# Two feed-forward layers with their up and gate units first, and six of eleven down units from seven products of block sums

## Chip, cores and metric

The kernel runs on one core of a Trainium2 chip. The metric is the device time of one execution in microseconds; before the change its median over three runs is 840.65 us (839.73 to 840.66). TensorE (PE) does the matrix products, VectorE (DVE) and ScalarE (ACT) the element-wise work, GpSimd (POOL) some of it beside DMAs, SyncE (SP) issues most DMAs.

## What is computed

Two transformer blocks over 256 tokens of width 1024, all in float32. Block one is a feed-forward layer at half weight (FFN1), a mixer of pooling and retention, a second feed-forward layer (FFN2) and a norm; block two is two kinds of attention and a third feed-forward layer (FFN3) with a short convolution. The change is in FFN1 and FFN2:

```python
D_MODEL, SEQ, D_FF = 1024, 256, 2816
def rmsnorm(x, gain):
    xf = x.astype(jnp.float32)
    y = xf * lax.rsqrt(jnp.mean(xf * xf, axis=-1, keepdims=True) + EPS)
    return (y * gain.astype(jnp.float32)).astype(x.dtype)

def swiglu(x, w1, w3, w2):
    return (jax.nn.silu(x @ w1) * (x @ w3)) @ w2

def first_block(x, ...):
    h = x
    h = h + 0.5 * swiglu(rmsnorm(h, ffn1_norm[0]), ffn1_w1[0], ffn1_w3[0], ffn1_w2[0])
    ...  # mixer: h = h + concat(pool_mixer, retention) @ w_out
    h = h + 0.5 * swiglu(rmsnorm(h, ffn2_norm[0]), ffn2_w1[0], ffn2_w3[0], ffn2_w2[0])
    return rmsnorm(h, final_norm)
```

## The kernel before

**Units.** All weights pass through the core once, in 141 units of 128 x 2048 elements (1 MB). SP loads a unit into one of three slots of `raw`; ScalarE copies it, rounded to the fast matmul type fp32r, into `w_hi` (`hi`, `hi_in_loop`); VectorE writes the rest, `raw - w_hi`, into `w_lo` (`lo`, `lo_in_loop`). The data have the same two parts (`xhl`, `hhl`, `mhl`). A product is then three passes on TensorE: high by high, high by low, low by high. A load into a slot waits until the low part of the unit three before is done; a copy waits until TensorE has finished the unit three before. GpSimd takes one and a half low parts at each hand-off between layers (`lo_back`, `lo_whole`).

**A feed-forward layer.** The 2816 hidden columns are 11 blocks (`FI`) of 256. A block has an up unit and a gate unit (`col_unit`: eight chunks of 128 rows by two tiles of 128 columns, moving 512 columns for the high weights, both parts of x at once, and 256 for the low ones) and a down unit (`parted_row_unit`: 128 tokens by 512 columns into four banks of `acc`, 24 passes of 512). TensorE's order in the loop is up, gate, down of the block before. Up and gate products stand in the PSUM tile `wk`, in two banks each; ScalarE copies one half (`a_part`, `b_part`), VectorE adds the other (`a_add`, `b_add`) and multiplies by rstd, ScalarE takes the tanh, VectorE forms the hidden block `h_s`, which is split into `hhl`. The down products accumulate in `acc` over all eleven blocks.

**Hand-off.** The last down unit (`row_unit` with `closes`) ends its banks one after another; VectorE adds each to x (`add_residual`), and TensorE turns x for the next layer: the first half after bank 2 (`turn(closes, 0)`, waits for banks 0 and 1), the second inside `first_unit` at chunk 2 (waits for banks 2 and 3). Ahead of the adds in VectorE's queue stands `lo_first_half` of the next unit, behind which GpSimd's `lo_back` waits.

Every engine runs its own instruction list in the order written; semaphores join them, and nothing reorders.

## Time and profile before

| | |
|---|---|
| median of 3 runs | 840.65 us (839.73, 840.65, 840.66) |
| span of the profiled execution | 837.8 us |
| busy TensorE, VectorE, ScalarE, GpSimd | 99%, 76%, 53%, 11% |
| HBM read | 154.42 MB, 186 GB/s with the writes |
| chain that ended last | 98% TensorE |

The span is the time from the first to the last instruction of one execution; the time of a run has 2.85 us more around it. TensorE's busy time is of pipelined matmuls, so it shows whether the queue is full, not how well the array is used.

### The profile page before, as it was taken

How to read it: one execution, taken by the hardware profiler on the slowest of the kernel's cores; microseconds unless marked ns; L12 is line 12 of the kernel's file. 1: busy time of each engine (PE TensorE's matmuls, PEld its weight loads, DVE VectorE, ACT ScalarE, POOL GpSimd, SP SyncE). 2: the span in 40 equal slices, each digit the busy share in tenths (PEclk: the TensorE clock that was granted, in tenths of full speed). 3: DMA queues.
4: the chain of work that ended last, by engine and by line, in shares of the span. 5: the costliest groups of instructions: out<-in, count | busy, mean ns of one | idle time of the engine just before them, and what ended most of it. 6: DMA issues, size and time to landing. Idle time of an engine off the chain costs nothing.

```text
span 837.8 us, 13770 instructions
## 1 busy us (share of the span) xinstructions
PE 828.7 (99%) x5313; PEld 731.7 (87%) x5315; DVE 639.9 (76%) x791; ACT 447.6 (53%) x564; POOL 88.1 (11%) x93
## 2 busy tenths in 40 slices
PE   8999999999999999999999999999999999999996
PEld 6888888888988888888888899999998988888895
DVE  5786766667967587676667779897775898998897
ACT  6555444546324554544444756784425655665664
POOL 2000000004450300000000326000003000000001
PEclk9999999999999999999999999999999999999999
DMA  8876566564854467656656585567446455466541
GB/s 242 317 240 210 184 196 205 167 201 159 243 158 144 151 206 259 239 180 197 204 194 169 132 220 156 132 172 223 159 154 198 141 201 201 150 200 212 189 175 51
DMA packets 119970, 157.73 MB, mean 188 GB/s; under 512 B 4429, under 2 KB 104173, under 8 KB 119805
## 3 DMA queue, kind: packets, MB, share of 16 engines
q1 hardware_dynamic: 117292, 150.56, 56.9%
q0 software_dynamic: 1392, 5.34, 1.9%
q10 hardware_dynamic: 1248, 1.32, 0.5%
q8 instruction: 26, 0.43, 0.2%
q14 instruction: 12, 0.09, 0.0%
HBM read 154.42 MB, written 1.07 MB: 186 GB/s over the span
## 4 chain that ended last, share of the span: by engine, by line
PE 98%; DMA 1%; POOL 0%; ACTq 0%; DVE 0%; issue 0%; POOLq 0%; DVEq 0%
PE wk L1722 30%; PE acc L1844 20%; PE wk L1691 18%; PE wk L1730 16%; PE acc L1821 7%; PE wk L2171 1%; PE acc L2135 1%; PE acc L1738 1%; DMA x<-in_x 1%; PE acc L1691 1%; PE acc L2150 1%; PE wk L2233 1%; PE wk L2235 0%; PE acc L1857 0%; PE acc L2196 0%; PE wk L2031 0%
## 5 line engine op out<-in xcount | busy, mean ns | idle before, releaser
L1722 PE MATMUL wk<-xhl,w_hi 128*128 128x512 f32 x1104 | 268.9, 391 | 0.0
L1040 DVE TENSOR_TENSOR w_lo<-raw,w_hi 128x2048 fp32r<-128x2048 f32 x83 | 190.0, 2289 | 63.9 <-ACT w_hi L493 62.8
L1722 PEld LDWEIGHTS wk<-xhl,w_hi 128*128 128x128 f32 x1104 | 202.5, 188 | 38.9 <-issue 0.2
L493 ACT ACTIVATE w_hi<-raw 128x2048 fp32r<-128x2048 f32 x83 | 158.0, 1904 | 0.0
L1730 PEld LDWEIGHTS wk<-xhl,w_lo 128*128 128x128 f32 x1104 | 145.5, 191 | 8.0
L1730 PE MATMUL wk<-xhl,w_lo 128*128 128x256 f32 x1104 | 147.9, 282 | 0.0
L486 ACT ACTIVATE w_hi<-raw 128x2048 fp32r<-128x2048 f32 x55 | 104.6, 1910 | 51.6 <-PE wk L1691 29.9
L1023 DVE TENSOR_TENSOR w_lo<-raw,w_hi 128x2048 fp32r<-128x2048 f32 x48 | 110.2, 2300 | 21.3 <-ACT w_hi L486 21.1
L1844 PE MATMUL acc<-w_hi,hhl 128*128 128x512 f32 x480 | 119.4, 391 | 0.0
L1691 PE MATMUL wk<-xhl,w_hi 128*128 128x256 f32 x608 | 108.6, 286 | 0.0
L1844 PEld LDWEIGHTS acc<-w_hi,hhl 128*128 128x128 f32 x480 | 88.2, 188 | 17.1
L1691 PEld LDWEIGHTS wk<-xhl,w_hi 128*128 128x128 f32 x608 | 92.5, 191 | 1.0 <-issue 0.3
L1691 PE MATMUL wk<-xhl,w_lo 128*128 128x256 f32 x304 | 81.0, 283 | 0.0
L1844 PE MATMUL acc<-w_lo,hhl 128*128 128x512 f32 x240 | 59.3, 389 | 0.0
L1691 PEld LDWEIGHTS wk<-xhl,w_lo 128*128 128x128 f32 x304 | 56.1, 191 | 0.0
L1844 PEld LDWEIGHTS acc<-w_lo,hhl 128*128 128x128 f32 x240 | 45.0, 188 | 9.4
L867 POOL TENSOR_TENSOR w_lo<-raw,w_hi 128x1024 fp32r<-128x1024 f32 x4 | 9.6, 2394 | 385.3 <-DVE w_lo L1030 385.3
L556 ACT ACTIVATE hhl<-work 128x512 fp32r<-128x512 f32 x20 | 12.7, 633 | 56.4 <-PE acc L1844 45.9
L782 ACT ACTIVATE work<-work,conv 128x256 f32<-128x256 f32 x44 | 24.1, 595 | 33.3 <-DVE work L1594 30.1
L541 ACT ACTIVATE work<-wk 128x512 f32<-128x512 f32 x22 | 13.1, 596 | 53.3 <-PE wk L1730 53.2
L1603 DVE SCALAR_TENSOR_TENSOR work<-work,conv 128x255 f32<-128x255 f32 (+1 forms) x88 | 37.5, 479 | 1.8 <-ACT work L782 1.8
L550 ACT ACTIVATE work<-work 128x512 f32<-128x512 f32 x22 | 13.9, 632 | 40.3 <-DVE work L1116 40.3
(267 smaller groups left out, 965.6 us busy)
## 6 DMA issues: line engine op xcount, KB each, us to landing
raw<-in_ffn_w SPq DMA_DIRECT2D x65, 1024.0 KB, 5.4
raw<-in_w_in SPq DMA_DIRECT2D x24, 1024.0 KB, 6.8
raw<-in_w_ffn_in SPq DMA_DIRECT2D x22, 1024.0 KB, 5.1
raw<-in_w_ffn_out SPq DMA_DIRECT2D x11, 1024.0 KB, 4.9
raw<-in_w_out SPq DMA_DIRECT2D x8, 1024.0 KB, 4.9
arena<-bias_scratch POOLq DMA_DIRECT2D x4, 512.0 KB, 6.6
raw<-in_w_in SPq DMA_DIRECT2D x4, 512.0 KB, 7.1
raw<-in_cmp_w_k SPq DMA_DIRECT2D x2, 1024.0 KB, 5.5
```

Of the source, the lines that this page charges most:

```text
L486: nc.scalar.activation(w_hi[:, u % SLOTS], raw[:, u % SLOTS], ACT.Copy).then_inc(hi_done, 1)
L493: nc.scalar.activation(w_hi[:, s], raw[:, s], ACT.Copy).then_inc(hi_done, 1)
L550: nc.scalar.activation(t_s, a_s, ACT.Tanh, scale=0.5).then_inc(tanh_out, 1)
L782: nc.scalar.activation(k_n(dst, 2)[:, t], k_n(src, 2)[:, t], ACT.Identity, scale=conv[:, 2, bass.ds(f, 1)], bias=conv[:, 3, bass.ds(f, 1)]) \
L1023: nc.vector.tensor_tensor(w_lo[:, s], raw[:, s], w_hi[:, s].bitcast(F32), ALU.subtract) \
L1040: nc.vector.tensor_tensor(w_lo[:, s], raw[:, s], w_hi[:, s].bitcast(F32), ALU.subtract) \
L1603: nc.vector.scalar_tensor_tensor(out=new, in0=tile[:, 0:T - back], scalar=conv[:, 2 - back, bass.ds(f, 1)], in1=new, op0=ALU.mult, op1=ALU ...
L1691: mm = nc.tensor.matmul(dst, w, v, start=start and n == 0, stop=stop and n == len(pairs) - 1, skip_group_check=True)
L1722: mm = nc.tensor.matmul(bank, wh[:, c, cols], xhl[:, c].rearrange("p n t -> p (n t)"), start=c == 0, stop=False, skip_group_check=True)
L1730: mm = nc.tensor.matmul(bank[:, 0:T], wl[:, c, cols], xh[:, c], start=False, stop=c == DC - 1, skip_group_check=True)
L1821: mm = nc.tensor.matmul(acc[:, b], w, v[:, c, cols], start=opens and c == 0 and n == 0, stop=end and n == 2, skip_group_check=True)
L1844: mm = nc.tensor.matmul(acc[:, b], hhl[:, c, side, rows], w[:, c, cols], start=opens and n == 0 and c == 0, stop=False, skip_group_check=True)
```

## The change

In FFN1 and FFN2 the order on all engines is: blocks 0 and 1 as before with the down unit of block 0, then the up and gate units of blocks 2 to 10, then the other ten down units, `PAIRS` giving their blocks and `PLAN` their kind. The hidden blocks that wait are kept in `h_held`, 54 KiB a partition that lie over the arena.

A down unit is 2 x 2 blocks: tokens in two halves of 128, its 256 rows in two halves, its 1024 columns in two halves of 512. A folded unit (`PLAN` 1) forms seven products of sums of blocks, instead of eight of blocks, in the manner of Strassen and Winograd. VectorE makes the sums of the hidden blocks (`hidden_sums`) and of the weights (`sums_first`, `sums_second`); four of the seven weight items are such sums, and are split like the rest. The products accumulate over the six folded units in seven PSUM banks: the four of `wk`, which the up and gate units no longer need, and three of `acc`. At the end ScalarE, VectorE (`fold_corners`) and GpSimd (`corner`) add the four of `wk` to x, before the usual adds. Weight blocks lie in a ring of 12 blocks of 512, which replaces three slots of 2048 (`ws` keeps the slots aligned with the ring).

The gate half is no longer multiplied by rstd; the output rows are scaled by it instead (`scale_t`). The tables of the mixer are loaded from ScalarE's queue near the end of FFN1, not from GpSimd's at the start; the bias and gain loads start when FFN2's fourth late down unit is done; the small gate weights load near the end of FFN2. Several semaphores are merged. FFN3's work is as before.

```diff
+FB, RING = 512, 12
+ITEMS, PLAIN_ITEMS = 7, 4
+PLAN = (0, 1, 1, 0, 1, 1, 0, 1, 1, 0)
+A_S1, A_S2, A_S3, A_S4, A_12, A_22, A_11 = range(ITEMS)
+PRODUCTS = ((A_12, 0), (A_S4, 2), (A_11, 4), (A_S3, 5), (A_S1, 6), (A_S2, 7), (A_22, 1))
+PAIRS = (1, 4, 5, 2, 6, 7, 3, 8, 9, 10)
...
 # SP
+                if u is not None and sums_before(u):
+                    sp.wait_ge(w_sums, sums_before(u))
                 sp.dma_start(k_n(raw[:, slot], k), src).then_inc(raw_in[slot], 16)
...
 # ScalarE
+                def blocks_hi(q):
+                    u, blocks = down_unit(base, q), ITEMS - 4 if PLAN[q] else PLAIN_ITEMS
+                    act.wait_ge(raw_in[u % SLOTS], raw_count(u))
+                    ring_free(ring_place(q) + blocks - 1)
...
+                def sums_hi_part(q, j):
+                    k = folds_before(q)
+                    act.wait_ge(w_sums, 2 * (FOLDED * f + k) + j + 1)
+                    ring_free(ring_place(q) + 4 + 2 * j)
...
+                for q in range(1, DOWN - 1):
+                    blocks_hi(q)
+                    if PLAN[q]:
+                        sums_hi_part(q, 0)
+                        sums_hi_part(q, 1)
+                    if q == DOWN - 3 and f == 0:
+                        act.wait_ge(unit_done, down_unit(base, q - 2) + 1)
+                        act.dma_start(table, a["c_table"]).then_inc(tables_in, 16)
+                        act.dma_start(pool_ws, a["pool_w"][0].rearrange("g k n -> k g n")).then_inc(tables_in, 16)
...
 # GpSimd
+            def corner(f):
+                pool.wait_ge(corner_copied, 3 * f + 2)
+                step(nc.gpsimd.tensor_tensor(x_bank(3), x_bank(3), copy_5, ALU.add))
+                pool.wait_ge(corner_copied, 3 * f + 3)
+                nc.gpsimd.tensor_tensor(x_bank(3), x_bank(3), copy_3, ALU.add).then_inc(corner_added, 1)
...
             lo_back(U_MIX, 1)
+            corner(0)
             lo_whole(U_MIX + 1)
...
 # VectorE
+            def fold_corners(f, base):
+                done = (ITEMS - 1) * (FOLDED * (f + 1) - 1)
+                dve.wait_ge(product_done, done + 3)
+                dve.wait_ge(corner_copied, 3 * f + 1)
+                step(nc.vector.scalar_tensor_tensor(out=x_bank(0), in0=product_bank(4), scalar=scale_t[:, 0:1], in1=x_bank(0),
+                                                    op0=ALU.mult, op1=ALU.add))
+                dve.wait_ge(product_done, done + 6)
+                step(nc.vector.tensor_tensor(sum_2, product_bank(7), copy_1, ALU.add))
+                nc.vector.tensor_tensor(sum_3, product_bank(5), sum_2, ALU.add).then_inc(summed_3, 1)
...
+                step(nc.vector.scalar_tensor_tensor(out=x_bank(1), in0=sum_3, scalar=scale_t[:, 1:2], in1=x_bank(1),
+                                                    op0=ALU.mult, op1=ALU.add))
...
+                step(nc.vector.tensor_tensor(sum_4, product_bank(6), sum_2, ALU.add))
+                step(nc.vector.scalar_tensor_tensor(out=x_bank(2), in0=sum_4, scalar=scale_t[:, 0:1], in1=x_bank(2),
+                                                    op0=ALU.mult, op1=ALU.add))
...
+                def sums_first(q):
...
+                    nc.vector.tensor_tensor(k_n(weight_sums[k % 2][:, 0:2 * FB], 2), bcast(b12, 2),
+                                            k_n(raw[:, u % SLOTS, FB:3 * FB], 2), ALU.subtract).then_inc(w_sums, 1)
+                def sums_second(q):
...
+                    step(nc.vector.tensor_tensor(t2, b22, t1, ALU.subtract))
+                    nc.vector.tensor_tensor(t4, b21, t2, ALU.subtract).then_inc(w_sums, 1)
...
+                def hidden_sums(i):
+                    s1, s2, s3, s4, a12, a22, a11, a21 = (h_all[:, n * P:(n + 1) * P] for n in range(8))
+                    dve.wait_ge(h_out, i + (n0 + 1))
+                    nc.vector.tensor_tensor(s3, a21, a11, ALU.subtract)
+                    step(nc.vector.tensor_tensor(s1, a21, a22, ALU.add))
+                    step(nc.vector.tensor_tensor(s2, s1, a11, ALU.subtract))
+                    nc.vector.tensor_tensor(s4, a12, s2, ALU.subtract).then_inc(h_sums, 1)
...
-                    nc.vector.tensor_tensor(k_n(b_s, 2), k_n(b_s, 2), bcast(rstd_b[:], 2), ALU.mult) \
-                        .then_inc(b_out, 1)
...
+                for i in range(1, FI):
                     a_add(i)
                     a_part(i)
+                    if i < FI - 1:
+                        lo(base + 2 * i + 3)
+                    else:
+                        blocks_lo(0)
+                    h_part(i)
+                    b_add(i)
+                    h_mult(i)
+                    if IS_FOLDED[i]:
+                        hidden_sums(i)
+                    if i < FI - 1:
+                        lo(base + 2 * i + 4)
+                    else:
+                        sums_first(folds[0])
+                        sums_second(folds[0])
                     h_lo(i)
+                for q in range(1, DOWN - 1):
+                    blocks_lo(q)
+                    if PLAN[q]:
+                        if q != folds[0]:
+                            sums_second(q)
+                        sums_lo_part(q, 0)
+                        if q != folds[-1]:
+                            sums_first(folds[folds.index(q) + 1])
+                        sums_lo_part(q, 1)
                 lo(base + 3 * FI - 1)
+                fold_corners(f, base)
                 lo_first_half(base + 3 * FI)
...
 # TensorE
+                def folded_unit(q):
...
+                    for item, (part_a, bank) in enumerate(PRODUCTS):
+                        if item == 0:
+                            pe.wait_ge(lo_done, u + 1)
+                            pe.wait_ge(hl_out, n0 + PAIRS[q] + 1)
+                        elif item == 3:
+                            pe.wait_ge(sums_lo, 2 * k + 1)
+                        elif item == 5:
+                            pe.wait_ge(sums_lo, 2 * k + 2)
...
+                        mm = passes(product_bank(bank), ((ah, bh), (ah, bl), (al, bh)), opens and bank > 3, False)
+                        mm.then_inc(product_done if item < ITEMS - 1 else unit_done, 1)
...
+                    for i in range(2, FI):
+                        pe.wait_ge(a_sum, n0 + i)
+                        wide_unit(base + 2 * i + 1, [wk[:, t] for t in range(2)])
+                        pe.wait_ge(b_sum, n0 + i)
+                        wide_unit(base + 2 * i + 2, [wk[:, 2 + t] for t in range(2)])
+                    for q in range(DOWN - 1):
+                        folded_unit(q) if PLAN[q] else plain_unit(q)
+                    pe.wait_ge(lo_done, base + 3 * FI)
+                    pe.wait_ge(hl_out, n0 + FI)
+                    row_unit(ws(base + 3 * FI - 1), hhl, 0, closes=n_next)
```

## Rows read from the trace of the kernel before

**Rows 1.** Head of the page: span; busy time of each engine.

```profile
span 837.8 us, 13770 instructions
...
PE 828.7 (99%) x5313; PEld 731.7 (87%) x5315; DVE 639.9 (76%) x791; ACT 447.6 (53%) x564; POOL 88.1 (11%) x93
```

**Rows 2.** The page's chain that ended last, by engine.

```profile
PE 98%; DMA 1%; POOL 0%; ACTq 0%; DVE 0%; issue 0%; POOLq 0%; DVEq 0%
```

**Rows 3.** Chain in order of time, one loop trip of FFN1: start, us, what.

```profile
110.60 3.65 PE wk L1722 x16
114.26 1.91 PE wk L1730 x16
116.17 5.47 PE acc L1844 x24
```

**Rows 4.** Windows of one loop trip: length, PE, PEld, DVE, ACT, POOL busy.

```profile
106.56:123.14 16.58, 16.58 (x90) 14.35 (x89) 11.36 (x10) 7.88 (x8) 0.00 (x0) 1.00 0.59 190
```

**Rows 5.** Groups on VectorE, shapes apart: xcount, busy us, mean ns, idle.

```profile
L1040 DVE TENSOR_TENSOR w_lo<-raw,w_hi 128x2048 fp32r<-128x2048 f32 x83 | 190.0, 2289 | 63.9 <-ACT w_hi L493 62.8
...
L1030 DVE TENSOR_TENSOR w_lo<-raw,w_hi 128x1024 fp32r<-128x1024 f32 x4 | 4.9, 1226 | 4.2 <-ACT w_hi L486 4.2
...
L1677 DVE SCALAR_TENSOR_TENSOR arena<-x,last_r,arena 128x512 f32<-128x512 f32 x2 | 1.5, 748 | 0.5 <-POOL last_r L1006 0.5
...
L1447 DVE TENSOR_TENSOR sq<-sq 128x128 f32<-128x128 f32 x1 | 0.3, 293 | 0.0
```

**Rows 6.** Groups on ScalarE, shapes apart.

```profile
L493 ACT ACTIVATE w_hi<-raw 128x2048 fp32r<-128x2048 f32 x83 | 158.0, 1904 | 0.0
...
L556 ACT ACTIVATE hhl<-work 128x512 fp32r<-128x512 f32 x20 | 12.7, 633 | 56.4 <-PE acc L1844 45.9 <-DVE work L1136 10.5
```

**Rows 7.** Timeline of that trip: start us, us, engine, instruction.

```profile
110.64 0.60 ACT L541 ACTIVATE work<-wk 128x512 f32<-128x512 f32 x1 [3.10 <-PE wk L1730]
111.27 0.69 DVE L1111 TENSOR_TENSOR work<-wk,work 128x512 f32<-128x512 f32 x1 [1.41 <-ACT work L541]
...
118.00 0.68 DVE L1129 SCALAR_TENSOR_TENSOR work<-work 128x512 f32<-128x512 f32 x1
118.60 0.68 DVE L1132 TENSOR_TENSOR work<-work,rstd_b 128x512 f32<-128x512 f32 x1
```

**Rows 8.** Timeline of the hand-off from FFN1 to the mixer.

```profile
187.08 0.69 DVE L1140 TENSOR_TENSOR mhl<-work,mhl 128x512 fp32r<-128x512 f32 x1 [0.70 <-ACT mhl L556]
...
187.92 0.47 PE L1821 MATMUL acc<-w_hi,mhl 128*128 128x512 f32 x1
...
190.25 2.39 POOL L867 TENSOR_TENSOR w_lo<-raw,w_hi 128x1024 fp32r<-128x1024 f32 x1 [166.06 <-DVE w_lo L1030]
...
192.12 1.03 PE L1738 MATMUL acc<-cst,x 128*128 128x128 f32 x8
...
195.79 1.04 PE L1738 MATMUL acc<-cst,x 128*128 128x128 f32 x8
```

**Rows 9.** Groups on GpSimd, shapes apart.

```profile
L911 POOL TENSOR_TENSOR arena<-arena 128x512 f32<-128x512 f32 x4 | 13.1, 3267 | 15.0 <-DVE arena L1230 15.0
...
L996 POOL TENSOR_TENSOR arena<-x,arena 128x512 f32<-128x512 f32 x1 | 1.3, 1307 | 182.8 <-DVE x L1667 182.8
```

**Rows 10.** Timeline with GpSimd beside VectorE in the mixer.

```profile
205.97 2.29 DVE L1023 TENSOR_TENSOR w_lo<-raw,w_hi 128x2048 fp32r<-128x2048 f32 x1
...
206.20 3.23 POOL L911 TENSOR_TENSOR arena<-arena 128x512 f32<-128x512 f32 x1 [8.79 <-DVE arena L1230]
```

**Rows 11.** DMA issues: KB each, median us from issue to landing.

```profile
raw<-in_ffn_w SPq DMA_DIRECT2D x65, 1024.0 KB, 5.4
```

**Rows 12.** Timeline of the opening: four loads issued on the ScalarE queue.

```profile
1.39 2.01 ACTq L477 DMA_DIRECT2D x<-in_x  x4
```

**Rows 13.** Windows at the end of the span, columns as in Rows 4.

```profile
833.00:835.00 2.00, 0.00 (x0) 0.00 (x0) 1.05 (x2) 1.39 (x3) 0.59 (x1) 1.00 0.41 153
835.00:838.00 3.00, 0.00 (x0) 0.00 (x0) 0.00 (x0) 0.00 (x0) 0.00 (x0) 0.61 0.66 248
```

More of the change, by code:

```diff
@@ L113, with ws, down_unit, folds_before @@
 T_COS, T_SIN, T_DEC, T_RC, T_COLS = 0, 256, 512, 512 + HR * DEC, 512 + HR * DEC + 4 * T
+def ws(u):
+    return (u - (u >= U_FFN1 + 3 * FI - 1) - (u >= U_FFN2 + 3 * FI - 1)) % SLOTS
+def down_unit(base, q):
+    return base + 2 * FI + 1 + q
+def folds_before(q):
+    return sum(PLAN[:q])
+def ring_place(q):
+    places = [ITEMS if folded else PLAIN_ITEMS for folded in PLAN]
+    return -sum(places) % 4 + sum(places[:q])
+def ring_block(base, q, n):
+    return (4 * ws(base + 2 * FI + 1) + ring_place(q) + n) % RING
+def ring_parts(base, q, n, count):
+    b = ring_block(base, q, n)
+    fit = min(count, RING - b)
+    return ((b, 0, fit),) if fit == count else ((b, 0, fit), (0, fit, count - fit))
+def sums_before(u):
+    for f, base in enumerate((U_FFN1, U_FFN2)):
+        q = u - SLOTS - down_unit(base, 0)
+        if 0 <= q < DOWN and PLAN[q]:
+            return 2 * (FOLDED * f + folds_before(q) + 1)
+    return 0
 def bucket_runs():
@@ L185, in build @@
         nr = sb("nr", [P, 3, 8])
-        a_s, b_s, t_s, h_s = (work[:, n] for n in range(4))
-        part = work[:, 4]
+        a_s, b_s, t_s, part = (work[:, n] for n in range(4))
+        h_all = work[:, 4:6].rearrange("p a n -> p (a n)")
+        h_s = work[:, 5]
+        copy_1, sum_2, sum_3, sum_4 = (work[:, n] for n in (4, 2, 3, 4))
+        scale_t = sb("scale_t", [P, 2])
         wide_low = work[:, 0]
@@ L1963, in ffn, with wide_unit @@
[L1963 to L1965 removed]
+                def wide_unit(u, banks):
+                    pe.wait_ge(hi_done, u + 1)
+                    for t in range(2):
+                        split_high(ws(u), t, banks[t])
+                    pe.wait_ge(lo_done, u + 1)
+                    for t in range(2):
+                        mm = split_low(ws(u), t, banks[t])
+                    mm.then_inc(unit_done, 1)
@@ new lines, in plain_unit @@
+                def plain_unit(q):
+                    u, both = down_unit(base, q), h_both(f, PAIRS[q])
+                    pe.wait_ge(hi_done, u + 1)
+                    pe.wait_ge(hl_out, n0 + PAIRS[q] + 1)
+                    for side, w in ((0, ring_hi), (1, ring_hi), (0, ring_lo)):
+                        if w is ring_lo:
+                            pe.wait_ge(lo_done, u + 1)
+                        for bank in range(BANKS):
+                            half, tt = divmod(bank, 2)
+                            for c in range(2):
+                                b = ring_block(base, q, 2 * c + half)
+                                mm = nc.tensor.matmul(acc[:, bank], both[:, c, side, tt * P:(tt + 1) * P],
+                                                      w[:, b * FB:(b + 1) * FB], start=False, stop=False,
+                                                      skip_group_check=True)
+                    mm.then_inc(unit_done, 1)
```

451 lines of the change are left out of this document (277 added, 174 removed).

## The prediction, written before the changed kernel was timed

> **What bounds the kernel now.** I read the head of the page first: a span of 837.8 us in which TensorE is busy 99% [rows 1]. The three timed runs have a median of 840.65 us, so 2.85 us lie outside the span; I add to the profiled execution and carry those 2.85 us over unchanged. Then the chain that ended last: 98% of it is TensorE [rows 2]; on its own this could hide short waits, so I read the chain in order of time through one loop trip of FFN1 [rows 3]. There the units follow one another without a hole: an up or gate unit takes 5.56 us (3.65 + 1.91), a down unit 5.47. The 24 passes of 128x512 in the down unit cost 5.47 / 24 = 0.228 us each, and that is what a dropped pass is worth. In the same 16.58 us VectorE works 11.36 and ScalarE 7.88 [rows 4]; they idle because they wait for TensorE. So TensorE's queue is the time, and the other engines matter only where they would be late.
>
> **What it gives.** A folded down unit has seven products of three passes, 21 instead of 24. Six of them in each of two layers: 6 x 3 x 0.228 = 4.10 us a layer, 8.2 us in all. Nothing else leaves TensorE: the up, gate and plain units keep their passes.
>
> **What hides, phase one.** Up and gate units now alternate, 11.1 us a pair. VectorE must do per pair two low parts of 2048, two adds, three products and, for a folded pair, four 128-wide sums and a 896-wide low part. A 2048 instruction takes 2.29 us, 1024 1.23, 128 0.29 [rows 5], 512 0.69 [rows 7]; the straight line through them gives 1.76 for 1536 and 1.09 for 896 (estimates). Two neighbours that don't wait for each other start 0.60 apart though each takes 0.68 [rows 7], so I count 0.08 less for an independent one and 0.04 more for one that waits for its predecessor. That sums to about 10.0 of 11.1 us: hidden. ScalarE needs 6.6 (copies of 1.90 and about 0.6 [rows 6]). Each us by which VectorE passed 11.1 would cost 1 us in each of some eight pairs a layer; I see none. The removed product by rstd (0.68 us on VectorE [rows 7]) is off the path: nothing. The new numbering of slots, the merged semaphores and the earlier release in FFN3 issue no extra work on TensorE: nothing.
>
> **Phase two, VectorE's queue.** Here VectorE, not TensorE, sets the pace. A folded unit costs it: low part of three blocks 1.68, two dependent 512 sums 1.34, low parts of the sums 2 x 1.14, the first sums of the next fold 1.14, together 6.44 us. TensorE needs 21 x 0.228 = 4.79, ScalarE about 3.6 for its copies (1.48 + 2 x 1.06 by the line through 0.63 and 1.90 [rows 6]). A plain unit costs VectorE 2.21 and TensorE 5.47. So plain, fold, fold is 15.1 against 15.0 us: balanced over three units, but behind by 1.65 us at each fold, and any lag at the start stays.
>
> It does start with a lag. Count from the start of the last gate unit. ScalarE copies a product 0.04 us after it ends, for 0.60, and VectorE follows at once [rows 3, 7], so VectorE goes on at 5.56 + 0.67 = 6.2. Queued there before the first folded unit's low part are the add and the product (1.3), the first sums (1.2), the second sums (1.4) and the low part of the last hidden block (0.6); then the low part itself, 1.76. It is done at 12.5. TensorE starts 0.15 us after a release (187.77 to 187.92 [rows 8]), so at 12.7, and has finished the plain unit ahead at 11.03: a wait of 1.6. From then on I add VectorE's queue in order: sums of unit 1 ready 15.9, unit 2 22.4, plain 24.6, fold 31.0, fold 37.5, plain 39.7, fold 46.1, last fold 51.4 (it has no next sums). TensorE against it: unit 1 runs 12.7 to 17.5; unit 2 can do its last two products (1.37 us) only after 22.4 and ends at 23.9, another 1.6 us lost; the plain unit gives the lag back, and folds 4, 5, 7, 8 end at 34.2, 39.0, 49.2, 54.0. The last plain unit's low part waits for ScalarE's copy (behind the copies of the last sums, done 52.0) and ends at 54.35: 0.5 us more. TensorE begins it at 54.5; without waits, at 11.03 + 6 x 4.79 + 2 x 5.47 = 50.7. **Lost in phase two: 3.8 us a layer.** New waits stand inside TensorE's folded units, ahead of the fourth and the sixth product, with the rest of the unit queued behind them; these are the waits just counted. A new wait of the load queue on the second sums, with all later loads behind it, holds each load 1.3 us longer than the low part alone did; the slack below covers it.
>
> **Hand-off.** Before, the first pass of the closing unit and its turn are 4.20 us apart, the first and second turn 3.67, without a hole [rows 8]. The turn needs banks 0 and 1 added to x. VectorE now does six corner instructions first: three with a scalar from a column (0.75 [rows 5]), three plain (0.69 [rows 7]), each waiting for its predecessor, 4.56 us; then the half low part 1.15; then the two adds, 0.67 + 0.75. From 54.3 this ends at 61.4. TensorE wants to turn at 54.5 + 4.2 = 58.7 and goes on at 61.55: **2.85 us lost.** Even a VectorE that has nothing else to do can't begin the second corner before the last fold's sixth product, 0.7 us ahead of the closing unit, which leaves 1.8 us of this. Then bank 3: GpSimd starts its half low part (2.39 [rows 8]) at 60.0 behind VectorE's half, and only then adds two corners. Its 512-wide addition took 1.31 us once and 3.27 in four other places [rows 9]. The slow one started while a 2048-wide VectorE instruction with two SBUF operands ran [rows 10]; in the corner's time VectorE reads PSUM in every instruction, so I take 1.31; 3.27 would add 3.9 us a layer. The corners end at 65.3 (0.1 us between steps), the add at 66.15, the turn starts at 66.3; it was due at 61.55 + 3.67 = 65.2: **1.1 us lost.** The Trainium skill (SBUF — State Buffer, section "Who interferes with whom") says that GpSimd blocks while a VectorE instruction with two SBUF inputs holds the port pair they share, and not beside one with a single SBUF input. The trace agrees at the one place read here: 2.06 us of overlap and about 1.2 us of work. By that rule the corner keeps its price and the sum stays; by the 3.27 row alone the time would be 856.2.
>
> **Moved loads.** The two table loads go from GpSimd's queue into ScalarE's, between the last sums of one fold and the copy of the next; four issues there took 2.01 us [rows 12], so two push that copy by 1 us, of which some 0.4 reach TensorE in FFN1. The bias and gain loads (2.6 MB) now start together in FFN2's second half. A trip moves 190 GB/s with the DMA engines 59% busy [rows 4], so they need about 8 us of engine time where 41% is free. A weight load lands in 5.4 us [rows 11] and the loads for the last folds are issued 7 to 10 us before their use: hidden; without that cover up to 3 us. Removing the gate column's load from the opening frees a queue on which TensorE doesn't wait: nothing.
>
> **The sum.** Per layer 3.8 + 2.85 + 1.1 - 4.1 = +3.65 us; two layers +7.3, and 0.4 for the issues: +7.7. The span becomes 845.5, the time 848.4 us. What a run can tell from no change is 0.2%, 1.7 us: 838.97 to 842.3 counts as the same.
>
> **The rivals.** *VectorE is cheaper than its rows* (the other side). Everything from 6.2 to 61.4 is one VectorE queue of 55 us. Were its instructions some 7% cheaper, the waits would fall to about 4 us a layer and the change would be even; from there on it is faster. At 15% the first wait is 0.8, the turns 0.8 and 1.0: 2.6 lost, 4.1 gained, -1.5 a layer, 838.0 us with the 0.4 of the issues; at 20% 836.7. For it: neighbours overlap by 0.08 us, and more may overlap in a queue that never waits. Against: 83 low parts average 2289 ns, and no row is under the line. 17%.
>
> *Only the floors remain.* VectorE catches up within the plain units and the waits are 1.6 at the first fold, 1.8 and 1.1 at the turns, 4.5 a layer: 840.65 + 2 x 0.4 + 0.4 = 841.9 us, no change that can be told. For it: 15.1 and 15.0 are equal within my estimates. Against: the lag of unit 2 has no plain unit ahead in which it could be made up. 12%.
>
> *GpSimd slow*: both corner additions at 3.27: 848.4 + 7.8 = 856.2 us. 8%.
>
> *The moved loads are late*: 3 us more in FFN2: 851.4 us. 5%.
>
> *The clock falls in a wait.* The granted clock was 1.00 (2.4 GHz) over 2 us in which TensorE had no instruction, and its mean was 0.61 in the idle 3 us after them, between the two levels [rows 13]. A wait of 2.8 us lies between what these rows show. If the clock fell to 1.2 GHz at each hand-off for one unit, 5.56 us would be added twice: 859.5 us. 3%. The Trainium skill (TensorE: Matmul & The Clock Gate, section "Part 1: The HAM clock gate") says that activity releases the throttle and idleness brings it back, which speaks against any change that makes TensorE wait; the last rows agree that this happens.
>
> **How the numbers follow.** My forecast, 848.4 us, has 55%; its own range is 844 to 854, from the pace of VectorE (2% of its queue either way, 1.1 us a layer) and the corner and load costs above. Faster by over 0.2%: the first rival, 0.17. Same: the second, 0.12. Slower: the forecast and the other three, 0.71. The range for the time, 836.5 to 854.5, leaves out GpSimd slow, the clock, and the ends of the others, under 2 in 10.
>
> **What would show it.** In the changed profile: folded units of 4.79 us where nothing waits; TensorE idle before the first two folded units on the low parts and sums of VectorE (1.6, then about 0.3, 0.4 and 0.9 within unit 2); VectorE over 95% busy through the down units; two waits at each hand-off, on VectorE's add and on the add behind GpSimd's corner; the up and gate pairs still 11.1 us. I am wrong if VectorE's queue reaches the last low part well before TensorE does, if the turns don't wait, or if phase one stretches.

## The result and the profile after

The changed kernel takes 849.91 us (median of four runs, 849.70 to 850.29); the kernel before, beside it, 840.19 (839.59 to 840.66). The ratio is 1.0118, 95% interval 1.0103 to 1.0132: slower by 9.7 us where the forecast said 7.7. (The 2.85 us that I put around the span compared a median with the span of a faster run: the changed kernel's profiled run took 849.93 us with a span of 848.1, so 1.8 us lie around it. The forecast didn't depend on it.) One of the four runs of queue filled below took 904.02 us and is left out of its median. The head of the changed kernel's page and its chain by engine answer to [rows 1, 2]:

```profile
span 848.1 us, 13404 instructions
...
PE 828.6 (98%) x5277; PEld 726.3 (86%) x5279; DVE 703.3 (83%) x896; ACT 472.5 (56%) x599; POOL 90.4 (11%) x95
...
PE 91%; DVE 5%; issue 1%; POOL 1%; ACT 1%; DMA 1%; POOLq 0%; ACTq 0%; DVEq 0%
```

TensorE is busy as long as before (828.6 us) although it runs six folds a layer with three passes fewer each, VectorE works 63 us more, and 5% of the chain is now VectorE. Where TensorE waits (what waited, on whom, us in total, times, longest):

```profile
PE acc L1996 <- DVE x L1215: 6.0, 3, 2.6
PE acc L1949 <- DVE w_lo L1298: 3.2, 2, 1.6
...
PE wk L1949 <- DVE w_lo L1332: 1.2, 2, 0.6
...
PE acc L2079 <- DVE w_lo L1184: 0.3, 2, 0.2
```

L1996 are the turns, L1949 the folds' passes, L2079 the closing unit. The chain through FFN1, from the last gate unit on (start, us, what), answers to [rows 3]:

```profile
134.08 3.65 PE wk L1980 x16
137.73 1.93 PE wk L1988 x16
...
144.84 1.75 DVE w_lo L1298
146.59 1.14 DVE w_lo L1332
...
158.13 5.62 PE acc L2221 x24
163.75 1.40 PE acc L1949 x6
...
173.60 5.62 PE acc L2221 x24
```

Up and gate units take 5.56 us as before. A plain unit (L2221) takes 5.62 instead of 5.47, and the two folds between 163.75 and 173.60, where nothing waits, 9.85: 4.92 each instead of 4.79. Between 139.66 and 156.45 the chain runs through VectorE. The timeline of the hand-off answers to [rows 8]:

```profile
189.07 0.75 DVE L1276 SCALAR_TENSOR_TENSOR x<-wk,scale_t,x 128x512 f32<-128x512 f32 x1
...
193.60 1.22 DVE L1190 TENSOR_TENSOR w_lo<-raw,w_hi 128x1024 fp32r<-128x1024 f32 x1
194.74 2.06 DVE L1215 SCALAR_TENSOR_TENSOR x<-acc,scale_t,x 128x512 f32<-128x512 f32 x3
...
194.96 2.35 POOL L1021 TENSOR_TENSOR w_lo<-raw,w_hi 128x1024 fp32r<-128x1024 f32 x1 [36.35 <-DVE w_lo L1190]
197.27 1.28 POOL L1034 TENSOR_TENSOR x<-x,sq 128x512 f32<-128x512 f32 x1
...
189.21 0.50 PE L2079 MATMUL acc<-w_hi,hhl 128*128 128x512 f32 x1 [0.15 <-DVE w_lo L1184]
...
196.20 1.09 PE L1996 MATMUL acc<-cst,x 128*128 128x128 f32 x8 [2.62 <-DVE x L1215]
...
201.47 1.04 PE L1996 MATMUL acc<-cst,x 128*128 128x128 f32 x8
```

The corner chain runs from 189.07 to 193.6, then the half low part, then the adds; TensorE turns at 196.20, 6.99 us after the closing unit began, where it took 4.20 before. The second turn is 5.27 us behind it (3.67 before), and in FFN2 4.60.

To place the loss I take four times from each kernel's timeline: from the first down unit of FFN1 to its first turn; from the first turn to the second; from there, through the mixer, to the first turn of FFN2; and from that to FFN2's second turn. What a layer costs is the sum of the differences of its two times from those of before.

| kernel (us) | median, minus that of before run beside it | FFN1 to first turn | turn to turn | on to FFN2's first turn | turn to turn |
|---|---|---|---|---|---|
| before | 0 | 158.98 | 3.67 | 270.10 | 3.67 |
| changed | +9.7 | 162.36 | 5.27 | 273.54 | 4.60 |
| all plain | +2.9 | 160.35 | 3.66 | 271.49 | 3.67 |
| plain shift, all plain | +2.0 | 159.92 | 3.65 | 271.05 | 3.67 |
| no corners | +1.2 | 159.59 | 3.66 | 270.81 | 3.66 |
| low part first | +12.7 | 163.91 | 4.67 | 275.16 | 4.60 |
| no block sums | +1.4 | 158.73 | 4.65 | 269.91 | 4.60 |
| sums early | +9.9 | 162.55 | 5.34 | 273.67 | 5.28 |
| queue filled | +6.9 | 161.01 | 5.32 | 272.13 | 5.04 |
| GpSimd low part | +16.1 | 164.78 | 5.91 | 275.90 | 5.04 |
| corner in PSUM | +4.2 | 161.11 | 3.75 | 272.26 | 3.73 |
| GpSimd plain | +21.1 | 166.60 | 5.30 | 280.48 | 5.30 |
| held low, all plain | -0.6 | 158.71 | 3.66 | 269.89 | 3.68 |
| five folds, all fixes | -2.0 | 156.59 | 6.19 | 267.67 | 4.31 |

The changed kernel's layers cost 3.38 + 1.60 = 4.98 and 3.44 + 0.93 = 4.37 us. In its profile the first down unit also starts 0.70 us later (33.84 against 33.14); eleven of the twelve experiments, with nearly the same opening, have 32.8 to 33.2, so I count this as the opening's own variation. From FFN2's second turn to block two's last turn the two kernels take the same time to 0.1 us.

### The profile page after: what moved, and what is told of

It reads as the page before. It is cut to its first block, busy times and chain, and to the rows that moved or that the text cites. A ratio compares the mean times of both kernels' runs of the same rounds, so it can differ in the third digit from the quotient of the medians.

```text
span 848.1 us, 13404 instructions
## 1 busy us (share of the span) xinstructions
PE 828.6 (98%) x5277; PEld 726.3 (86%) x5279; DVE 703.3 (83%) x896; ACT 472.5 (56%) x599; POOL 90.4 (11%) x95
## 4 chain that ended last, share of the span: by engine, by line
PE 91%; DVE 5%; issue 1%; POOL 1%; ACT 1%; DMA 1%; POOLq 0%; ACTq 0%; DVEq 0%
PE wk L1980 30%; PE wk L1949 20%; PE wk L1988 16%; PE acc L2102 8%; PE acc L2079 5%; PE acc L2221 3%; PE acc L1949 2%; PE wk L2482 1%; PE acc L2446 1%; PE acc L1996 1%; DVE w_lo L1332 1%; DVE w_lo L1298 1%; PE acc L2461 1%; DVE sq L1314 1%; DMA x<-in_x 1%
## 5 line engine op out<-in xcount | busy, mean ns | idle before, releaser
L1184 DVE TENSOR_TENSOR w_lo<-raw,w_hi 128x2048 fp32r<-128x2048 f32 x84 | 193.4, 2304 | 24.9 <-ACT w_hi L585 24.8
L585 ACT ACTIVATE w_hi<-raw 128x2048 fp32r<-128x2048 f32 x91 | 173.7, 1910 | 51.0 <-PE wk L1949 29.8
L1949 PE MATMUL wk<-xhl,w_hi 128*128 128x256 f32 x608 | 108.6, 286 | 0.0
L1949 PEld LDWEIGHTS wk<-xhl,w_hi 128*128 128x128 f32 x608 | 92.5, 191 | 1.0 <-issue 0.3
L1949 PE MATMUL wk<-xhl,w_lo 128*128 128x256 f32 x304 | 81.0, 283 | 0.0
L1200 DVE TENSOR_TENSOR w_lo<-raw,w_hi 128x2048 fp32r<-128x2048 f32 x29 | 66.4, 2289 | 2.2 <-ACT w_hi L592 1.1
L1949 PEld LDWEIGHTS wk<-xhl,w_lo 128*128 128x128 f32 x304 | 56.1, 191 | 0.0
L592 ACT ACTIVATE w_hi<-raw 128x2048 fp32r<-128x2048 f32 x29 | 55.2, 1904 | 0.0
L2102 PE MATMUL acc<-w_hi,hhl 128*128 128x512 f32 x192 | 47.7, 391 | 0.0
L2102 PEld LDWEIGHTS acc<-w_hi,hhl 128*128 128x128 f32 x192 | 35.3, 188 | 6.8
L645 ACT ACTIVATE work<-wk 128x512 f32<-128x512 f32 x22 | 13.1, 597 | 50.1 <-PE wk L1988 50.1
L640 ACT ACTIVATE work<-wk 128x512 f32<-128x512 f32 x22 | 13.2, 598 | 43.3 <-PE wk L1988 43.3
L1298 DVE TENSOR_TENSOR w_lo<-raw,w_hi 128x1536 fp32r<-128x1536 f32 (+2 forms) x20 | 34.6, 1755 | 1.8 <-ACT w_hi L679 1.8
L1949 PE MATMUL wk<-w_hi,h_held 128*128 128x512 f32 x96 | 33.3, 400 | 1.4 <-DVE w_lo L1332 1.2
L679 ACT ACTIVATE w_hi<-raw 128x1536 fp32r<-128x1536 f32 (+2 forms) x20 | 29.0, 1477 | 4.4 <-PE acc L2221 4.4
```

The source lines that it names most:

```text
L585: nc.scalar.activation(w_hi[:, ws(u)], raw[:, u % SLOTS], ACT.Copy).then_inc(hi_done, 1)
L592: nc.scalar.activation(w_hi[:, ws(base + c)], raw[:, s], ACT.Copy).then_inc(hi_done, 1)
L679: cast = nc.scalar.activation(ring_hi[:, b * FB:(b + count) * FB], raw[:, u % SLOTS, n * FB:(n + count) * FB], ACT.Copy)
L1184: nc.vector.tensor_tensor(w_lo[:, ws(u)], raw[:, u % SLOTS], w_hi[:, ws(u)].bitcast(F32), ALU.subtract) \
L1200: nc.vector.tensor_tensor(w_lo[:, s], raw[:, r], w_hi[:, s].bitcast(F32), ALU.subtract) \
L1298: low = nc.vector.tensor_tensor(ring_lo[:, cols], raw[:, u % SLOTS, n * FB:(n + count) * FB], ring_hi[:, cols].bitcast(F32), ALU.subtract)
```

## The experiments

### What is lost where: leaving work out

**All plain.** The plan is all zeros: the new order without folds, sums and corners.

```
-PLAN = (0, 1, 1, 0, 1, 1, 0, 1, 1, 0)
+PLAN = (0,) * 10
...
-                fold_corners(f, base)
```

> The new order alone: all ten held blocks go through plain units, no folds, no block sums, no corners. Theory (order is free, TensorE's queue sets the time): no waits in either layer, and a time of 840.2 us plus whatever a plain unit takes above the 5.47 us of before. If the 5.62 us seen in the changed kernel comes with reading the held blocks, nine units a layer add 18 x 0.15 = 2.7 us: 842.9, and 843.6 with the 0.7 us that the opening was longer. Rival (the slower passes come from VectorE's load during the folds): plain units at 5.47 and 840.2 to 840.9 us. Second rival: the order has a wait of its own, which would show as TensorE idle at the switch from up and gate units to down units.

Measured: 842.54 us, ratio 1.0033 (1.0021 to 1.0046), no wait in either layer. Each layer costs 1.4 us, as nine units by 0.15 would. So the order has no wait of its own, and the slower pass stays although VectorE has little to do: the first theory.

**No corners.**

```
-                fold_corners(f, base)
...
-                nc.scalar.activation(copy_1, product_bank(4), ACT.Copy).then_inc(corner_copied, 1)
...
-            corner(0)
```

> The six corner instructions on VectorE, the three copies on ScalarE and the two additions on GpSimd are left out, so the four corner products never reach x; the folds and their 21 passes stay. Theory (the waits at both turns are this work): 2.62 us at each first turn, 0.72 at the second turn of FFN2 and some 0.6 of lower clock in FFN1 go: 849.9 - 6.6 = 843.3 us, with the clock at 1.00 through both hand-offs; the waits at the first folds stay at 1.6. Rival (the turns wait for VectorE's queue behind the folds, whatever stands in it): turns still wait by more than 1 us, 847 us or more.

Measured: 840.84 us. Both turns wait no more, the folds' waits stand as they were:

```profile
PE acc L1936 <- DVE w_lo L1286: 3.2, 2, 1.6
...
PE wk L1936 <- DVE w_lo L1320: 1.2, 2, 0.6
```

That is 8.5 us off (9.7 to 1.2), not 6.6: 2.77 + 1.61 and 2.73 + 0.94 by the table, 8.05, and the rest is mostly the opening (33.05 against 33.84). My 6.6 added idle times, and an idle time is shorter than what a wait costs from start to start: the first turn idles 2.62 but comes 2.79 later. So the corner work costs 4.4 and 3.7 us a layer, as much as the 4.1 that the folds were to give.

**No block sums.** VectorE's and ScalarE's work on the sums of weight blocks is left out; four of seven products read what lay in the ring.

```
-                        sums_lo_part(q, 0)
...
-                            sums_first(folds[folds.index(q) + 1])
-                        sums_lo_part(q, 1)
```

> The sums of weight blocks, their copies and their low parts are left out, so four of seven products read whatever those ring places held; TensorE's passes, the corners and the hidden sums stay. VectorE then has 1.7 us of work in a folded unit instead of 6.4. Theory (VectorE paces phase two): no wait at the first fold or inside unit 2, and the first turn waits about 1.5 us instead of 2.62, since the second corner can't begin before the last fold's sixth product: (1.59 + 0.60 + 0.15 + 1.1) x 2 = 6.9 us less, 843.0 us. If the slower passes (4.92 us a fold, 5.62 a plain unit) come from VectorE's load they return to 4.79 and 5.47 and the time is 840.3; if they come with the place of the held blocks they stay. Rival (the waits are ScalarE's or the loads'): over 847 us.

Measured: 841.08 us; nothing waits inside the folds, the first folds idle 0.6 where the theory had no wait, and the first turn 1.7 instead of 2.62:

```profile
PE acc L1980 <- DVE x L1209: 4.8, 4, 1.7
...
PE acc L1933 <- DVE w_lo L1292: 1.1, 2, 0.6
```

So the work on block sums was the lag of phase two. The edit takes their copies from ScalarE too; that VectorE was the late engine shows in the changed kernel's chain, which runs through VectorE up to 156.45. The time lies between the two numbers of the first theory, below 843.0 in part since that again added idle times. Which of the two holds the pace of passes says: the mean of a pass on the held blocks in the groups, which counts the overlap with its neighbours, stays at 396 ns as in the changed kernel (389 to 391 on `hhl`), so VectorE's load isn't what slows them. The turn of 1.7 is the floor the prediction set at 1.8.

### Whether VectorE's queue sets the time

**Low part first.**

```
-                        sums_first(folds[0])
-                        sums_second(folds[0])
                     h_lo(i)
                 for q in range(1, DOWN - 1):
                     blocks_lo(q)
+                    if q == folds[0]:
+                        sums_first(q)
+                        sums_second(q)
```

> VectorE makes the first folded unit's low part ahead of that unit's block sums instead of behind them; nothing else changes. Theory (one VectorE queue paces the stretch from the last gate unit to the end of the second fold): the wait of 1.59 us at the first fold goes and comes back inside the first and second folded units, ahead of products that use the sums; time within 0.5 us of 849.9. Rival (each wait adds by itself): 1.6 us less in each layer, 846.7 us.

Measured: 852.32 us, 3.0 more than the changed kernel (12.7 against 9.7): outside both. The wait at the first fold falls to 0.57 and comes back inside the folds, as the first theory had it; but VectorE's timeline shows two new idle times in each layer, since it now comes too early for ScalarE's copies:

```profile
141.79 0.69 DVE L1381 TENSOR_TENSOR hhl<-work,hhl 128x512 fp32r<-128x512 f32 x1 [0.70 <-ACT hhl L659]
143.16 1.76 DVE L1298 TENSOR_TENSOR w_lo<-raw,w_hi 128x1536 fp32r<-128x1536 f32 x1 [0.69 <-ACT w_hi L679]
```

0.70 + 0.69 = 1.39 us of idle VectorE, and the first turn is 1.55 and 1.62 later: what VectorE loses here, the turn loses.

**Sums early.** The opposite edit: work moved into VectorE's idle times.

```
                     else:
+                        sums_first(folds[0])
                         blocks_lo(0)
                     h_part(i)
+                    if i == FI - 1:
+                        sums_second(folds[0])
```

> In the last trip of up and gate units VectorE makes the first sums of the first folded unit ahead of the low part of the first plain unit, and the second sums right behind the tanh product, so that they fill its two idle times of 0.33 and 0.71 us there; no work is added or removed. Theory (every us of VectorE's queue from the last gate unit to the turn is a us of the time): all of it starts 1.04 us sooner, the wait at the first fold falls from 1.6 to about 0.6, and the first turn comes about 1 us sooner: 849.9 - 2.1 = 847.8 us. Rival (VectorE catches up behind the second fold anyway, and the turn is set from the last fold on): the wait at the first fold falls, the one at the turn grows by as much, 849.9 us.

Measured: 849.48 us, first turns unchanged to 0.2. That is the rival's number, but not its account: the wait at the first fold rose (1.81 and 1.74 instead of 1.59), and the one at the turn stayed at 2.6. The theory's number failed for the same reason as before: the sums left the place between the product and the low part, where they had covered ScalarE's copies, and the same two idle times opened (0.70 and 0.69). The pace there is a chain through both engines.

**Queue filled.** On top of sums early, ScalarE copies the first fold's blocks ahead of the last hidden block, VectorE makes their low part in the same place.

```
                     b_part(i)
-                    if i < FI - 1:
-                        hi(base + 2 * i + 4)
+                    hi(base + 2 * i + 4) if i < FI - 1 else blocks_hi(1)
                     h_hi(i)
```

> As the kernel with the first sums made early (849.5 us), but its new idle time of VectorE, 0.70 + 0.69 us, is filled too: ScalarE copies the first folded unit's blocks ahead of the last hidden block, and VectorE makes their low part ahead of that block's. Theory (VectorE's queue from the last gate unit to the turn sets the time, and the earlier run failed only because the idle time moved behind ScalarE): no wait at the first fold, all of VectorE's later work and the first turn 1.4 us sooner in each layer, 846.6 us. Rival (the turn is set from the last fold on): the waits move behind, 849.5 us.

Measured: 846.68 us against 846.6. The first turns come 1.35 and 1.41 us sooner than in the changed kernel, and TensorE waits at the first fold no more; about 0.5 us of that wait comes back in two short gaps inside this fold, and the second fold and the turn idle as long as before, only earlier:

```profile
154.16 0.51 PE L1949 MATMUL wk<-w_hi,h_held 128*128 128x512 f32 x1 [0.60 <-DVE w_lo L1332]
...
193.90 1.66 PE L1996 MATMUL acc<-cst,x 128*128 128x128 f32 x8 [2.62 <-DVE x L1215]
```

So VectorE's queue sets the end, with ScalarE's copies in it; the rival, that only the work from the last fold on counts, falls.

### The hand-off

**GpSimd low part.** GpSimd makes the next unit's low part whole.

```
-            lo_back(U_MIX, 1)
+            lo_whole(U_MIX)
             corner(0)
...
-                lo_first_half(base + 3 * FI)
```

> At the hand-off GpSimd makes the whole low part of the next stage's first unit while VectorE does its corners, instead of the half behind VectorE's half; VectorE goes from the corners to the adds at once. Theory (the wait at the first turn is VectorE's queue, that at the second GpSimd's): the first turn waits 1.15 less, about 1.5 us; GpSimd starts when the unit's copy is done (190.2 in the changed kernel's FFN1), needs about 4.6 us, then the corners 2.6, so the second turn waits no more: 2 x (1.15 + 0.9) = 4.1 less, 845.8 us, or 845.2 if the clock stays up in FFN1. Rival (GpSimd is slowed beside VectorE): the low part lands after 197, the next unit waits for it, no gain or a loss.

Measured: 855.70 us, 6 us slower than the changed kernel: a loss as in the rival, but from another cause. GpSimd's low part kept its price, and a VectorE instruction stood still:

```profile
189.54 0.69 DVE L1280 TENSOR_TENSOR work<-wk,work 128x512 f32<-128x512 f32 x1
190.27 4.15 DVE L1282 SCALAR_TENSOR_TENSOR x<-work,scale_t,x 128x512 f32<-128x512 f32 x1
...
189.28 4.59 POOL L1028 TENSOR_TENSOR w_lo<-raw,w_hi 128x2048 fp32r<-128x2048 f32 x1 [31.68 <-ACT w_hi L585]
```

L1280 reads one operand in PSUM (wk) and runs beside GpSimd in 0.69; L1282 reads both in SBUF (work, x), was begun 1 us into GpSimd's instruction and ends 0.55 us behind it, 4.15 instead of 0.75 us (4.11 in FFN2). The Trainium skill (SBUF — State Buffer, section "Who interferes with whom") says that a VectorE instruction with two inputs in SBUF contends with a GpSimd instruction that reads SBUF, and that the order of issue decides who blocks; these rows agree, here with VectorE as the one that waits. I had cited the page only for the other order. GpSimd's two corners behind it took 1.73 and 1.59 us instead of 1.28.

**Corner in PSUM.** The same, with VectorE's two later sums left in PSUM; ScalarE's copy of the first of them is released one VectorE instruction later.

```
-        copy_1, sum_2, sum_3, sum_4 = (work[:, n] for n in (4, 2, 3, 4))
+        copy_1, sum_2 = (work[:, n] for n in (4, 2))
+        sum_3, sum_4 = product_bank(5), product_bank(6)
```

> As the kernel in which GpSimd makes the whole low part at the hand-off (855.7 us), but VectorE leaves the two later corner sums in PSUM instead of in SBUF, so that none of its instructions there has all operands in SBUF. Theory (the 4.15 us instruction there stood behind GpSimd's because both had only SBUF operands): that instruction takes 0.75 again; the first turn comes 1.1 us sooner than in the changed kernel and the second waits no more: 849.9 - 4.1 = 845.8 us, 845.2 if the clock stays up in FFN1. Rival (any VectorE instruction waits beside GpSimd's there): 854 us or more.

Measured: 843.99 us, ratio 1.0049 (1.0032 to 1.0066); 1.8 below the expected 845.8, of which 0.8 is the opening (33.02 against 33.84) and some 0.6 the clock, which stayed at 1.00 behind the first turn.

```profile
190.49 0.75 DVE L1283 SCALAR_TENSOR_TENSOR x<-wk,scale_t,x 128x512 f32<-128x512 f32 x1
...
189.50 4.61 POOL L1030 TENSOR_TENSOR w_lo<-raw,w_hi 128x2048 fp32r<-128x2048 f32 x1 [31.71 <-ACT w_hi L587]
...
194.13 1.09 PE L1996 MATMUL acc<-cst,x 128*128 128x128 f32 x8 [1.37 <-DVE x L1217]
```

The instruction is back at 0.75, the first turn is 1.25 sooner, and turn to turn is 3.75, as before the change but for 0.08. So the second turn waited for GpSimd's queue, and that wait goes when GpSimd no longer waits for VectorE's half. The two corners are back at 1.29.

**GpSimd plain.** GpSimd makes the low parts of the two plain units between folds.

```
+                    if q in (4, 7):
+                        dve.wait_ge(lo_done, u)
...
+                    if q in (3, 6):
+                        continue
                     blocks_lo(q)
```

> GpSimd makes the low parts of the two plain units between the folds (2.2 us each on VectorE, two per layer). Theory (VectorE's queue is what is late, GpSimd has nothing to do there): VectorE is 4.4 us ahead at the end; the waits ahead of the first of these units stay (2.9 a layer), the one at the last plain unit goes (0.3), and the first turn falls to what the last fold's sixth product allows, about 1.8 us: 1.3 less a layer, 847.3 us. Rival (GpSimd works little while VectorE runs instructions with two operands in SBUF, as in the changed kernel's phase two nearly all are): the low parts take far over 4.6 us, the plain units wait for them, and the time is above 850 us.

Measured: 860.69 us: above 850 as in the rival, but not for its reason. GpSimd was not slowed (4.75 us); VectorE arrived at the next fold early and stood until GpSimd was done, because low parts are counted in order:

```profile
160.05 1.76 DVE L1315 TENSOR_TENSOR w_lo<-raw,w_hi 128x1536 fp32r<-128x1536 f32 x1 [4.58 <-POOL w_lo L1038]
...
155.20 4.75 POOL L1038 TENSOR_TENSOR w_lo<-raw,w_hi 128x2048 fp32r<-128x2048 f32 x1 [132.90 <-ACT w_hi L679]
```

So 2.2 us of VectorE's work became 4.6 to 4.7 us of its waiting at three of the four places, and 7.4 at the last, where GpSimd came to the unit later. What GpSimd would do beside a running VectorE there stays open.

### The slower passes

**Plain shift**: the held blocks begin 32 bytes later. **Held low**: the region that holds them lies at the bottom of SBUF and everything else 64 KiB higher. Both on the kernel with ten plain units.

```
+HELD_OFF = 8
-            lo = HELD_AT[f][PAIRS.index(j)] * 256
+            lo = HELD_AT[f][PAIRS.index(j)] * 256 + HELD_OFF
```

```
-ARENA_AT = 163808
+ARENA_AT = 16512
+        low_place = sb("low_place", [P, 64 * 256])
         raw = sb("raw", [P, SLOTS, UNIT])
```

> The kernel with ten plain units (842.5 us), with one change: the held hidden blocks begin 32 bytes later in each partition; same size, same order, same instructions. Theory (the slower passes, 5.62 us for 24 instead of 5.47, come from the address at which the held blocks begin): the plain units return to 5.47 and 18 x 0.15 = 2.7 us go, 839.8 us. Rival (they come from reading that region of memory, or from the order of passes in a plain unit): still 5.62 and 842.5 us.

> The kernel with ten plain units (842.5 us) again, with the region that holds the hidden blocks moved from the top of SBUF to its bottom, and every other tensor 64 KiB up; nothing else changes. Theory (the slower passes come from where the stationary operand lies): the plain units that read the held blocks return to about 0.228 us a pass and 2.7 us go (839.8 us); if a high place as such were slow, the other down units, whose operand now lies higher, would be the slow ones. Rival (they come from the form of the plain unit and not from the place): 0.234 a pass and 842.5 us as before.

Measured: 841.57 and 839.26 us (+2.0 and -0.6 by the table), against 842.54 without either (+2.9); the last is 0.9991 of before (0.9981 to 1.0001). Timeline of one plain unit (16 passes, then 8) of the three kernels: all plain, plain shift, held low.

```profile
144.40 3.91 PE L2205 MATMUL acc<-w_hi,h_held 128*128 128x512 f32 x16
148.14 2.04 PE L2205 MATMUL acc<-w_lo,h_held 128*128 128x512 f32 x8
```

```profile
144.98 3.88 PE L2206 MATMUL acc<-w_hi,h_held 128*128 128x512 f32 x16
148.70 2.03 PE L2206 MATMUL acc<-w_lo,h_held 128*128 128x512 f32 x8
```

```profile
144.09 3.79 PE L2206 MATMUL acc<-w_hi,h_held 128*128 128x512 f32 x16
147.72 1.98 PE L2206 MATMUL acc<-w_lo,h_held 128*128 128x512 f32 x8
```

From start to start 16 passes take 3.74, 3.72 and 3.63 us: 0.234, 0.232 and 0.227 a pass. So the place of the held blocks sets the pace. What about the place does isn't settled: 32 bytes give about a quarter, and "high is slow" is out, since the first down unit kept its pace (its first 8 passes 1.84 us from start to start before and here) when its own operand moved 64 KiB up. In held low all other tensors moved too, so the distance between the held blocks and the weights is a rival that no run parts from the place itself.

### All together

The fixes of queue filled, corner in PSUM and held low, and five folds instead of six, with the pairs, their places and the ring's numbering to match, and with ScalarE's copy and VectorE's low part of the closing unit behind the first of the corner work:

```
-PLAN = (0, 1, 1, 0, 1, 1, 0, 1, 1, 0)
+PLAN = (0, 1, 0, 1, 1, 0, 1, 1, 0, 0)
...
+                lo(base + 3 * FI - 1)
                 dve.wait_ge(product_done, done + 6)
```

> What the runs point to, together: the held blocks low in SBUF, VectorE's queue filled around the last gate unit, GpSimd making the whole low part at the hand-off with the corner sums in PSUM; and the plan changed from six folds to five, so that a plain unit stands behind the first fold, where the second lost 1.1 us, and another between the last fold and the closing unit, under which most of the corner work fits. Theory: per layer the folds give 5 x 0.68 = 3.4 us and the order takes 0.27 (the first unit behind a down unit starts 0.03 sooner); no wait at the first or second fold, small ones inside the pairs of folds (VectorE 12.9 against TensorE 9.6 for two, with 3.3 of slack in the plain unit ahead), and 0.2 to 0.6 at the first turn: 0.5 to 1.0 us lost, 2.1 to 2.6 gained a layer, so 835 to 836 us where the kernel before takes 839.8. Rival (VectorE's lag comes back inside each pair of folds, or the ring of weight blocks keeps it from working ahead in the plain units): 838 us or more.

Measured: 837.92 us against 839.90 of before beside it, ratio 0.9979 (0.9970 to 0.9988): the one version faster than both, but 2 us above its forecast. Held low, all plain, in which no unit is folded, is at -0.6 by the table, so folding as such gives some 1.4 us here (each median has about 0.8 us either way), of the 6.8 that ten folds are worth by passes. Down to the first turns the forecast holds: they come 2.39 and 2.43 us sooner than before. The rest is lost at FFN1's second turn (6.19, not 3.67) and some at FFN2's (4.31):

```profile
185.66 1.92 ACT L588 ACTIVATE w_hi<-raw 128x2048 fp32r<-128x2048 f32 x1 [3.78 <-PE acc L2222]
...
187.71 4.62 POOL L1031 TENSOR_TENSOR w_lo<-raw,w_hi 128x2048 fp32r<-128x2048 f32 x1 [32.33 <-ACT w_hi L588]
...
195.84 1.09 PE L1997 MATMUL acc<-cst,x 128*128 128x128 f32 x8 [1.78 <-DVE x L1218]
```

ScalarE's copy of the next stage's first unit still waited for the plain unit ahead of the closing one (3.78 us idle), GpSimd's low part behind it ended at 192.3, and bank 3's corners came last. Taking GpSimd's corners ahead of that, or freeing that copy earlier, is worth up to 2.5 us in FFN1 by the table; it wasn't tried. FFN2's 0.6 has another path: its chain runs through the next stage's load (455.53 to 463.03), then ScalarE's copy of it and ScalarE's part of the turned x behind that, for which TensorE waits 0.35.

## Why the prediction was right, and where it was not

The sum, +7.7 us, met +9.7, and its terms are of this size (us a layer):

| step | forecast | measured | how |
|---|---|---|---|
| three passes less in six folds | -4.10 | -2.56 | 154.63 us from first down unit to closing unit before; 152.07 after without waits |
| waits in phase two | +3.8 | +3.14 | 155.21 - 152.07 |
| first turn | +2.85 | +2.79 | 6.99 - 4.20 |
| second turn | +1.1 | +1.60, +0.93 | 5.27 and 4.60 - 3.67 |
| table loads on ScalarE's queue | +0.4 in FFN1 | 0 | FFN1 has no more waits up to its first turn than FFN2 |

(152.07 is 5.47 for the first down unit, 100.19 for nine pairs of up and gate units, 3 x 5.62 and 6 x 4.925.)

**The gain was mis-sized**, by 1.5 us a layer. The step "a dropped pass is worth 0.228" took the pace of passes that read one hidden buffer for passes that read another. At 0.234 a fold saves 5.47 - 4.92 = 0.55 instead of 0.68 (0.8 a layer), three plain units lose 0.15 each (0.45), and nine pairs lose 0.03 each, since the unit behind a down unit had started that much sooner (0.27). The second is shown by held low, and the first by five folds, where with the held blocks low two folds without a wait take 9.52 us instead of 9.85; the third is read from the chains (11.13 against 11.10 a pair).

```profile
170.20 1.36 PE acc L1950 x6
...
179.72 5.46 PE acc L2222 x24
```

**Phase one hidden**: right, no wait in it. **Phase two paced by VectorE**: right, by no block sums, low part first and queue filled; the sign set for it, VectorE over 95% busy, came (96%, 47.30 of 49.41 us). First fold: 1.6 forecast, 1.59 idle (1.74 from start to start); inside unit 2: 1.65 forecast, 1.1 measured (0.35 and 0.77 from start to start); ahead of the closing unit: 0.5 forecast, 0.15 idle (0.3). That the sum is smaller fits the slower passes, which give VectorE time; this is argued and not shown. I had written the queue as VectorE's alone; sums early shows that ScalarE's two copies belong to it.

**Hand-off**: right in place and size, by no corners and corner in PSUM. From the start of the last gate unit the first turn was forecast at 61.55; it came at 62.12 and 62.17. The corners on GpSimd took 1.28 each, where 1.31 was taken from [rows 9].

**The rivals.** VectorE did not get cheaper: 0.69 and 0.75 for 512, 1.22 for 1024, as in [rows 5, 7]. GpSimd slow and moved loads late did not happen. "Only the floors" had the first fold and about the second turn, but lacked unit 2 and put the first turn at 1.8, where 2.79 was lost. The clock rival came true in part: in FFN1 the granted clock was 0.56 on average over 3.4 us behind the first turn, and in FFN2, behind a wait of the same length, 1.00. The windows (length, then busy times, the granted clock third from last), FFN1's wait and what follows, then FFN2's:

```profile
193.58:196.20 2.62, 0.00 (x1) 0.00 (x1) 2.60 (x4) 0.25 (x1) 1.24 (x1) 1.00 0.02 6
...
197.20:200.60 3.40, 3.40 (x12) 2.73 (x12) 1.46 (x3) 2.48 (x8) 3.24 (x4) 0.56 0.58 198
```

```profile
472.39:475.01 2.62, 0.01 (x1) 0.00 (x0) 2.60 (x4) 0.26 (x1) 1.29 (x1) 1.00 0.35 91
...
476.01:479.40 3.39, 2.89 (x15) 2.15 (x14) 1.47 (x3) 2.55 (x8) 3.23 (x4) 1.00 0.65 143
```

It cost 0.67 us (5.27 against 4.60), not twice 5.56. It came in one layer; it held 3.4 us, in which at 0.56 some 1.5 us of TensorE's work is lost (3.40 x 0.44); and 0.93 of that is time in which, as in FFN2, the second turn would have waited anyway.

That the total came out this near owes something to luck, since errors of both signs met. Over the two layers the gain was 3.1 us too high, and the clock and the opening, 0.7 each, stood in no sum; against these the waits of phase two were 1.3 too high, the table loads 0.4, and the turns without the clock 0.5. That leaves 2.3 us: the profile's excess over the forecast (4.98 + 4.37 + 0.70 = 10.05 against 7.7).

## What to carry to other kernels

Trading TensorE passes for VectorE work pays, by these runs, where VectorE's whole queue, with the copies that it waits for, has slack up to the next point at which TensorE needs its result; here the corner work alone cost what the folds could give. Look for a unit to put between the last of the new work and the hand-off, and keep instructions with only SBUF operands on VectorE and GpSimd out of each other's time there. And when an operand moves to another buffer, its price per pass has to be measured at the new place.

## What the runs showed of the hardware that I had not expected

- The same 128x512 pass took 0.234, 0.232 or 0.227 us by the place of its stationary operand in SBUF, with the weight loads at 188 ns each; the first was so with VectorE busy (the changed kernel) and not (all plain), the last too (five folds and held low).
- A VectorE instruction with both operands in SBUF took 4.15 us instead of 0.75 behind a GpSimd instruction of 4.59; one with an operand in PSUM ran beside it at 0.69.
- After a wait of TensorE of 2.6 us at a first turn the granted clock fell to 0.50 (1.2 GHz) at seven of ten such places (five kernels, two layers); after 1.4 to 1.7 us at none of four. In GpSimd low part, whose first turns waited 5.0 us, it fell within the wait at both. Behind waits of 2.6 us a fall cost 0.4 to 0.7 us, by the times from turn to turn, where the second turn waited as well.
